# Key norms taken from the unit's own product, preceding tokens on four column groups, and another order of units and gate tiles

### What does this kernel compute?

```python
SEQ, D_MODEL, HEADS, HEAD_DIM = 512, 2048, 8, 128
def l2_normalize(x):
    return x * lax.rsqrt(jnp.sum(x * x, axis=-1, keepdims=True) + L2_EPS)

def hybrid_layer(x, ...):
    h = rms_norm(x, attn_norm)
    proj = h @ w_in          # q|k|v (3*1024), z, a, b, LRU x, LRU y, two merge gates (2*2048)
    o_gdn = gated_deltanet_branch(qkv, z, a, b, ...)
    o_lru = rglru_branch(xb, yb, ...)
    merged = sigmoid(gate_gdn) * (o_gdn @ w_branch_gdn) + sigmoid(gate_lru) * (o_lru @ w_branch_lru)
    x = x + merged @ w_out
    h = rms_norm(x, mlp_norm)
    return x + square(relu(h @ w_up)) @ w_down     # d_ff = 8192

def gated_deltanet_branch(...):
    qkv = silu(causal_depthwise_conv(qkv, conv_w))  # width 4, over tokens
    q, k = l2_normalize(q), l2_normalize(k)
    ...
def gated_delta_rule_chunked(q, k, v, g, beta):
    g = jnp.cumsum(g, axis=-1)
    k_beta, v_beta = k * beta[..., None], v * beta[..., None]
    decay = jnp.where(causal, jnp.exp(g[..., :, None] - g[..., None, :]), 0.0)
    lower = jnp.where(strict, (k_beta @ k.T) * decay, 0.0)
    t_inv = inverse(eye + lower)
    u, w = t_inv @ v_beta, t_inv @ (k_beta * jnp.exp(g)[..., None])
    ...
```

### What does the change do?

The keys are stored without their norm. A unit takes the squared norms from the diagonal of its own product of keys with keys, applies their reciprocal with beta to the columns of the triangular matrix, and takes the root (a power of 0.5 on GpSimd) for the values. Beta is no longer loaded in a broadcast form. The tokens before a query tile's own (32 columns of them now, 64 before) are multiplied on four column groups instead of two, once in every two pieces. The units share the time as 1.3, 1.2, 1.2, 1.2, 1.1, 0.9, 0.6, 0.5 instead of equally. Gate tile g0 moves from the segment of x4 x5 to that of x6 x7, and the first half of g1 from that of x6 x7 to the one behind.

```diff
-    ("x4 x5", "-g7 g0"),
-    ("x6 x7", "g1-"),
-    ("", "-g1 g2 g3 l0 l1 l2 l3"),
+    ("x4 x5", "-g7"),
+    ("x6 x7", "g0"),
+    ("", "g1 g2 g3 l0 l1 l2 l3"),
...
+UNIT_SHARES = (1.3, 1.2, 1.2, 1.2, 1.1, 0.9, 0.6, 0.5)
...
-CONV_AT = {"k": (0, 0.8, 1.8, 3.0, 4.6, 6.0, 7.4, 9.8, 11.5, 13.0, 14.5), "v": (0, 0.8, 1.8, 3.0, 4.6, 6.0, 7.4)}
+CONV_AT = (0, 0.8, 1.8, 3.0, 4.6, 6.0, 7.4)
...
# GpSimd
+                    elif job == "invert" and stage == 2:
+                        sc = sc_of[:, index % 2]
+                        pool.wait_ge(k_squares, index + 1)
+                        nc.gpsimd.tensor_tensor(sc[:, 9, :], sc[:, 8, :], halves4[:, :], ALU.pow).then_inc(k_norms, 1)
...
# TensorE, direct(n)
-                if kind == "q":
-                    parts.append((own_f, 0, norm_bank("q", index)))
...
+                if n in BEFORE_OF:
+                    bank = norm_bank("q", index)
+                    for piece in (BEFORE_OF[n], n):
+                        for j, (m, k0, _, _) in enumerate(PIECES[piece]):
+                            rows = slice(k0 % 4 * NBW, (k0 % 4 + 1) * NBW)
+                            mm = nc.tensor.matmul(ps[rows, bank, :], own_f[:, k0, 0:NBW],
+                                                  raw(piece)[:, j * HALF:(j + 1) * HALF], start=k0 < 4, stop=k0 >= count - 4)
+                        if piece != n:
+                            mm.then_inc(piece_done[piece % DONE], 1)
...
-                    elif job == "conv" and stage == 7 and TILES[index][0] == "k":
-                        for c in range(CHUNKS):
-                            mm = nc.tensor.matmul(ps[:, norm_bank("ss", K_TILES.index(index)), c:c + 1], th_t[:, c * P:(c + 1) * P], ones[:, 0:1],
-                                                  start=True, stop=True)
...
-                    elif job == "conv" and stage == 9 and TILES[index][0] == "k":
-                        for c in range(CHUNKS):
-                            mm = nc.tensor.matmul(ps[:, norm_bank("rb", K_TILES.index(index)), c * P:(c + 1) * P], rs_t[:, c:c + 1].to_broadcast([P, P]), ident[:, :],
-                                                  start=True, stop=True)
...
# ScalarE, conv
-                    run(th_t[:, :], s_t[i % S_RING][:, :], ACT.Square).then_inc(sq_ready, 1)
...
-                    run(rs_t[:, :], ps[:, norm_bank("ss", n), 0:CHUNKS], ACT.Sqrt, bias=eps4[:, :]).then_inc(rs_ready, 1)
...
# VectorE, conv
-                    nc.vector.reciprocal(rs_t[:, :], rs_t[:, :]).then_inc(rr_ready, 1)
...
-                    tt(s_k[:, :], s_k[:, :], ps[:, norm_bank("rb", n), :], ALU.mult).then_inc(k_scaled, 1)
...
# VectorE, invert
-                    ts(sc[:, 6, :], b_col, 0.5, None, ALU.mult)
...
-                    tt(e_g[:, :, :], decay[:, :, :], b_bc[:, :, :], ALU.mult).then_inc(coef_done, 1)
+                    tt(decay[:, :, :], decay[:, :, :], all_heads(causal[:, :]), ALU.mult).then_inc(coef_done, 1)
...
-                    tt(lt[:, :, :], bank4(B_XT), e_g[:, :, :], ALU.mult).then_inc(lt_ready, 1)
+                    chain.then(tt(xts[:, :, :], bank4(B_XT), all_heads(ident[:, :]), ALU.mult))
+                    tt(lt[:, :, :], bank4(B_XT), decay[:, :, :], ALU.mult).then_inc(kk_read, 1)
+                    chain.then(nc.vector.tensor_reduce(sc[:, 8, :], xts[:, :, :], mybir.AxisListType.X, ALU.add))
+                    ts(sc[:, 8, :], sc[:, 8, :], 4 * L2_EPS, 0.25, ALU.add, ALU.mult).then_inc(k_squares, 1)
+                    dve.wait_ge(k_squares, u + 1)
+                    chain.then(nc.vector.reciprocal(sc[:, 6, :], sc[:, 8, :]))
+                    chain.then(stt(out=sc[:, 6, :], in0=sc[:, 6, :], scalar=0.25, in1=b_col, op0=ALU.mult, op1=ALU.mult))
+                    if last:
+                        tt(attn[:, :, :], decay[:, :, P - TO:P], per_head(sc[:, 6, :], TO), ALU.mult)
+                    else:
+                        tt(sc[:, 3, :], sc[:, 3, :], sc[:, 6, :], ALU.mult)
+                    dve.wait_ge(kk_read, u + 1)
+                    tt(lt[:, :, :], lt[:, :, :], per_head(sc[:, 6, :]), ALU.mult).then_inc(lt_ready, 1)
                     dve.wait_ge(lt_ready, u + 1)
...
-                    tt(rhs[:, :, :], bank4(B_XT), per_head(sc[:, 6, :]), ALU.mult).then_inc(vt_used, 1)
+                    dve.wait_ge(k_norms, u + 1)
+                    tt(rhs[:, :, :], bank4(B_XT), per_head(sc[:, 9, :]), ALU.mult).then_inc(vt_used, 1)
```

More of the change, by code:

```diff
@@ L77 @@
 LAND, DONE = 5, 4
-ABW = 32
+ABW = NBW = 32
 GROUP, GROUPS_LAND = 2, 4
@@ L251, in build_schedule @@
         if kind in "kv":
-            conv_read = put("conv", m, max(end, conv_read), CONV_AT[kind])[5]
+            conv_read = put("conv", m, max(end, conv_read), CONV_AT)[5]
         elif kind == "x":
@@ L266, in build_schedule @@
     first_at, last_at = cum[tick_of[spans[0][1]]] + 16.0, cum[merge - 4] - UNITS_END
-    starts = [next(at for at in range(len(cum)) if cum[at] >= first_at + u * (last_at - first_at) / UNITS)
+    starts = [next(at for at in range(len(cum))
+                   if cum[at] >= first_at + sum(UNIT_SHARES[:u]) * (last_at - first_at) / sum(UNIT_SHARES))
               for u in range(UNITS + 1)] + [merge - 4]
@@ L291 @@
 FOLD_TILES = [m for m, t in enumerate(TILES) if t[0] not in WIDE]
-K_TILES = [m for m in CONV_TILES if TILES[m][0] == "k"]
 X_TILES = [m for m, t in enumerate(TILES) if t[0] == "x"]
@@ L303, in is_direct @@
     return direct.pop()
+Q_PIECES = [n for n, piece in enumerate(PIECES) if TILES[piece[0][0]][0] == "q"]
+BEFORE_OF = dict(zip(Q_PIECES[1::2], Q_PIECES[0::2]))
 SPLITS = [n for n in range(len(PIECES)) if not is_direct(n)]
@@ L348, in norm_uses @@
                 keys.append(("decay", stage))
-            elif job == "conv" and TILES[index][0] == "k" and stage in (7, 9):
-                keys.append(("ss" if stage == 7 else "rb", K_TILES.index(index)))
             elif job == "qnorm" and stage == 2:
@@ L393, in build_program @@
         half_ba, half_bx = sb("half_ba", [P, HEADS]), sb("half_bx", [P, HEADS])
+        halves4 = sb("halves4", [P, GH])
         half_gn, nsp2, nsp4 = sb("half_gn", [P, 1]), sb("nsp2", [P, HEADS]), sb("nsp4", [P, HEADS])
-        eps, eps4, eps4q = sb("eps", [P, 1]), sb("eps4", [P, 1]), sb("eps4q", [P, 1])
+        eps, eps4q = sb("eps", [P, 1]), sb("eps4q", [P, 1])
         lam = sb("lam", [P, 6, HEADS])
@@ L401, in build_program @@
         r_col = sb("r_col", [P, 2])
-        r_bef, r_bcol = sb("r_bef", [P, 2, TO]), sb("r_bcol", [P, 1])
+        r_bef, r_bcol = sb("r_bef", [P, P // NBW, NBW]), sb("r_bcol", [P, 1])
         own_sum = sb("own_sum", [P, 2, COLS])
@@ L412, in build_program @@
         w_ga, w_gx = sb("w_ga", [P, 2, P]), sb("w_gx", [P, 2, P])
-        sc_of = sb("sc", [P, 2, 8, GH])
+        sc_of = sb("sc", [P, 2, 10, GH])
         with ExitStack() as unit_inputs:
-            ks, vs, g_bc, b_bc = [sb(n, [P, GH, P], where=unit_inputs) for n in ("ks", "vs", "g_bc", "b_bc")]
+            ks, vs, g_bc, unused_bc = [sb(n, [P, GH, P], where=unit_inputs) for n in ("ks", "vs", "g_bc", "unused_bc")]
         x1 = sb("x1", [P, KT, TO])
@@ L430, in build_program @@
                 y_t, th_t = [sb(n, [P, T], where=both) for n in ("y_t", "th_t")]
-                rs_t = sb("rs_t", [P, CHUNKS], where=both)
                 s_t = [sb(f"s_t{k}", [P, T], where=both) for k in range(S_RING)]
@@ L461, in build_program @@
         kv_dram = nc.dram_tensor("kv_scratch", (2 * HEADS, P, T), F32, kind="Internal").ap()
-        gb_dram = nc.dram_tensor("gb_scratch", (4 * HEADS, T), F32, kind="Internal").ap()
+        g_dram = nc.dram_tensor("g_scratch", (HEADS, T), F32, kind="Internal").ap()
         w_loaded = [sem(f"w_loaded{s}") for s in range(LAND)]
@@ L481, in build_program @@
         ab_act, ab_dve, ab_t, ab_tok = sem("ab_act"), sem("ab_dve"), sem("ab_t"), sem("ab_tok")
-        gb_stored = sem("gb_stored")
+        g_stored = sem("g_stored")
         lam_act, lam_dve = sem("lam_act"), sem("lam_dve")
         dve_chain, act_chain, pool_chain = sem("dve_chain"), sem("act_chain"), sem("pool_chain")
-        y_ready, th_ready, s_ready, sq_ready = sem("y_ready"), sem("th_ready"), sem("s_ready"), sem("sq_ready")
-        ss_done, rs_ready, rr_ready, k_scaled = sem("ss_done"), sem("rs_ready"), sem("rr_ready"), sem("k_scaled")
-        rb_done, q_sum_ready = sem("rb_done"), sem("q_sum_ready")
+        y_ready, th_ready, s_ready = sem("y_ready"), sem("th_ready"), sem("s_ready")
+        k_squares, k_norms = sem("k_squares"), sem("k_norms")
+        q_sum_ready = sem("q_sum_ready")
         kv_stored = [sem(f"kv_stored{k}") for k in range(S_RING)]
@@ L491, in build_program @@
         q_th_ready, qss_done, q_root_ready, q_ready = sem("q_th_ready"), sem("qss_done"), sem("q_root_ready"), sem("q_ready")
-        gb_in, kv_in, lru_w_in = sem("gb_in"), sem("kv_in"), [sem(f"lru_w_in{n}") for n in range(2)]
+        g_in, kv_in, lru_w_in = sem("g_in"), sem("kv_in"), [sem(f"lru_w_in{n}") for n in range(2)]
```

(63 more changed lines are left out.)

19 lines of the change are left out of this document (removed).

### Where does the old version spend its time?

How to read it: one execution, slowest core, us unless ns; L and a number is a source line. 1 busy time by engine, 2 the same in 40 slices (tenths; PEclk the granted TensorE clock), 3 DMA queues, 4 the chain that set the end, 5 groups by cost and what they waited for, 6 DMA issues and landing times.

```text
span 1040.4 us, 13988 instructions; the slowest of 8 cores (1034.6 to 1040.4 us)
## 1 busy us (share of the span) xinstructions
PE 882.2 (85%) x5802; PEld 480.7 (46%) x5802; DVE 390.2 (38%) x687; ACT 255.1 (25%) x380; POOL 17.3 (2%) x48
## 2 busy tenths in 40 slices
PE   6998999999999999999999998676666666666676
PEld 5677877766565576766764434121221211111122
DVE  5778575665565767666655201000000000000001
ACT  5655233332131244433433201111111100000000
POOL 2000000000000000000000000000000000000000
PEclk9999999999999999999999999999999999999999
DMA  9763377558786767858899999999999999999995
GB/s 262 225 180 108 96 192 177 182 147 242 175 235 165 202 163 216 227 162 224 272 330 342 323 300 343 340 345 333 344 346 327 341 346 340 336 345 344 332 345 212
DMA packets 69647, 272.15 MB, mean 262 GB/s; under 512 B 8624, under 2 KB 27056, under 8 KB 47824
## 3 DMA queue, kind: packets, MB, share of 16 engines
q1 hardware_dynamic: 68240, 266.99, 81.9%
q0 software_dynamic: 1344, 4.26, 1.0%
HBM read 266.45 MB, written 4.78 MB: 261 GB/s over the span
## 4 chain that ended last, share of the span: by engine, by line
PE 47%; DMA 42%; DVE 7%; issue 1%; ACT 1%; SPq 0%; DVEq 0%; ACTq 0%
PE ps L827 21%; DMA w_more<-w_stream_in 19%; DMA w_raw<-w_stream_in 16%; PE ps L856 12%; PE ps L863 5%; DMA w_late<-w_stream_in 5%; PE ps L868 4%; DMA w_early<-w_stream_in 3%; DVE y_t L1334 1%; DVE w_lo L1325 1%; PE ps L1008 1%; PE ps L1025 1%; PE ps L1021 1%; DVE act L1682 1%; DVE rstd L1695 1%
## 5 line engine op out<-in xcount | busy, mean ns | idle before, releaser
L827 PE MATMUL ps<-act,w_hi 128*128 128x512 f32 x768 | 259.1, 419 | 12.3 <-DVE act L1682 8.6
L827 PEld LDWEIGHTS ps<-act,w_hi 128*128 128x128 f32 x768 | 140.7, 193 | 56.1 <-issue 20.0
L1661 DVE TENSOR_TENSOR x<-x,ps 128x256 f32<-128x256 f32 x8 | 3.4, 421 | 413.3 <-PE ps L863 413.3
L827 PE MATMUL ps<-act,w_lo 128*128 128x512 f32 x384 | 154.2, 402 | 0.0
L856 PE MATMUL ps<-w_raw,own_f 128*64 128x512 f32 x416 | 99.9, 600 | 0.0
L856 PE MATMUL ps<-w_more,u_f 128*64 128x512 f32 x256 | 62.6, 605 | 34.0 <-DMA w_more<-w_stream_in 34.0
L827 PEld LDWEIGHTS ps<-act,w_lo 128*128 128x128 f32 x384 | 73.6, 192 | 17.6
L856 PE MATMUL ps<-w_more,gate 128*64 128x512 f32 x224 | 55.4, 605 | 24.6 <-DMA w_more<-w_stream_in 24.6
L856 PE MATMUL ps<-w_raw,gate 128*64 128x512 f32 x192 | 47.7, 605 | 23.6 <-DMA w_raw<-w_stream_in 23.6
L1240 ACT ACTIVATE own_sum<-ps 128x512 f32<-128x512 f32 x16 | 9.5, 597 | 228.1 <-PE ps L856 228.1
L1325 DVE TENSOR_TENSOR w_lo<-w_raw,w_hi 128x1024 fp32r<-128x1024 f32 x41 | 50.1, 1222 | 37.7 <-ACT w_hi L1074 37.2
(11 more groups left out here) (277 smaller groups left out, 1017.1 us busy)
## 6 DMA issues: line engine op xcount, KB each, us to landing
w_more<-w_stream_in SPq DMA_DIRECT2D x80, 1024.0 KB, 9.2
w_raw<-w_stream_in SPq DMA_DIRECT2D x125, 512.0 KB, 7.3
w_raw<-w_stream_in SPq DMA_DIRECT2D x57, 1024.0 KB, 9.1
w_late<-w_stream_in SPq DMA_DIRECT2D x20, 1024.0 KB, 9.3
w_early<-w_stream_in SPq DMA_DIRECT2D x20, 512.0 KB, 6.9
w_early<-w_stream_in SPq DMA_DIRECT2D x10, 1024.0 KB, 9.4
kv_scratch<-s_t POOLq DMA_DIRECT2D x16, 256.0 KB, 5.3
x_raw<-x_t_in SPq DMA_DIRECT2D x3, 1024.0 KB, 15.9
```

Of the source, the lines that this page charges most:

```text
L827: mm = nc.tensor.matmul(ps[:, bank, :], wt[:, SPLIT_INDEX[n] % SPLIT, w], a[:, k, :], start=first and kk == 0 and i == 0, stop=last and kk ...
```

### How long did it take before?

| | before |
|---|---|
| time, median of 3 runs | 1048.5 us (1047.16 to 1048.75) |
| profiled execution, span of the slowest core | 1040.4 us |
| spans of the 8 cores | 1034.6 to 1040.4 us |
| TensorE products busy | 882.2 us (85%) |
| VectorE busy | 390.2 us (38%) |
| ScalarE busy | 255.1 us (25%) |
| read from HBM | 266.45 MB |

### Faster or slower?

Change in run time: -0.36%.

| | before | after |
|---|---|---|
| time, median of 10 runs | 1048.62 us | 1045.16 us |
| ratio of after to before | | 0.9964 (95% interval 0.9953 to 0.9975) |
| profiled execution, span of the slowest core | 1040.4 us | 1044.3 us |
| spans of the 8 cores | 1034.6 to 1040.4 us | 1031.3 to 1044.3 us |
| TensorE products busy | 882.2 us | 865.9 us |

The account below looks back on a forecast made before the run. TensorE bounds the kernel to about 510 us, then saturated DMA engines. Savings of 20.8, 7 and 7 us less 12 us of gate-tile bytes give -23 us; 2 us for VectorE leaves -21 us: 1027 us, range 1018 to 1038.

Parts of the forecast that it names:

- VectorE's chain: Inversion steps of the two short units: 0.42 and 0.71 us on VectorE per step fill the time; TensorE will wait there.
- Two limits in turn, and the end as opening plus bytes: Whole kernel: TensorE hardly idle to about 510 us, DMA saturated later; TensorE time saved before the ring fills freely counts fully.
- Four column groups for the preceding tokens, 7 us of TensorE: The 32 products of the preceding tokens, about 14 us, take half on four column groups: 7 us saved.
- The key norms, 20.8 us of TensorE: Key norms' products, 9.8 and 7.9 us busy, and the 3.1 us wait for their reciprocal go: 20.8 us saved.
- The longer part on VectorE, 2 us: Between key products and first inversion step: about 2.2 us net more per unit, mostly hidden, costing 2 us in all.
- the rival's 3 us in each of eight units: Longer chain exposed in every unit, plus 1.2 us at ten steps in both short ones: 48 us, 1073 us; slower 0.04.
- The shares, no gain of their own: Unequal time shares of the eight units: the forecast's sum has no term for them.
- The gate tiles, 5 us of cost (12 less 7): Eight pieces moved behind the ring's opening: 7 us of TensorE less before it, 4.2 MB more behind it, 12 us.

### Why was the prediction wrong?

The forecast was 1027 us, 21 us less than before; measured were 1045.16 us, 3.5 us less (ratio 0.9964).

**The main cause: a wait for the keys and values that the forecast did not have.** The change gives the last two of the eight units 0.6 and 0.5 of an equal share of the time. There TensorE reached the product of the keys with themselves, with which a unit begins, 4 to 5 us after the load of its keys and values could be issued, and the load takes longer than that: 11.6 us at most, in a saturated stream. TensorE stood for 8.3 and 5.1 us, the ring stayed full, the DMA engines fell to 0.67 and 0.49 of a stretch where all time is theirs, and the clock to half speed for a while. With a second buffer for the keys and the loads issued earlier, all else as changed, the kernel took 1028.27 us (ratio 0.9819, interval 0.9746 to 0.9892; 0.985 against the undisturbed runs of the kernel before). So the wait is about 12 us of the 17.5 us that the forecast missed. The same edit on equal shares brought nothing (ratio 0.9981 against 0.9988), so it is the short units that need it. The forecast took the short units as a question of VectorE's chain alone; it never looked at what a unit must wait for before it begins. The trace of before had it: 10.5 to 13.7 us from load to key product, in units of one length, so a unit of half the length has about half of that (an estimate; 3.8 and 4.9 us were measured).

**Two limits in turn, and the end as opening plus bytes.** The forecast wrote the end as the moment at which the ring of weight buffers can fill freely (the opening, read as the first load of grouped pieces) plus the bytes still to come. This way of counting was right, but its two halves fared differently. To the opening the terms came to 33 us (20.8, 7 and 7, less 2), and it came 31.1 us earlier; that this is so near is luck, as the terms below missed in both directions and the unequal shares, counted as nothing, made up for them. From the opening to the end the forecast had 12 us more and 35.0 us more were measured; with the wait above gone (the second key buffer, in another series) it was 551 to 556 us on the eight cores instead of 565 to 574 us. In the two pairs of kernels that differ in the gate tiles alone and have no stall, the time from the opening to the end is longer by nearly the 12.3 us of the 4.2 MB: 11.5 us with equal shares, 10.9 us with unequal shares and a second key buffer. The Trainium skill, page "DMA: Bandwidth & Descriptors", section "Queues, rings and completion order", says that on each DMA engine descriptors are taken in ring order; the trace agrees: values issued behind the pieces at 488.7 us came in 11.6 us later, while the median over the loads of the values was 5.3 us.

**Four column groups for the preceding tokens, 7 us of TensorE.** Right in the products themselves. Their 64 records are busy 8.6 us (7.5 and 1.1 us in two groups), 0.134 us a record; on two groups the records of own tiles took 0.240 us (96.1 us for 400), 15.4 us for 64. That is 6.8 us.

**The key norms, 20.8 us of TensorE.** The products and their wait are gone, but only part of it became time. With the shares and gate tiles of before, so with this step and the column groups alone, the kernel took 1033.13 us (ratio 0.9868), and the opening came 9.2 us earlier, not the 27.8 us that the two steps were to save. Up to the opening TensorE's busy time fell by 18.6 us (483.1 to 464.5 us) where the forecast had 24.7 us: products overlap, so that a group's own busy time is more than what its removal saves, and the remaining own tiles' products took longer (0.247 against 0.238 us a record; behind a wait of 2.7 us the granted clock was 0.91 from 420 to 440 us, where it had been 1.00). TensorE's idle time rose by 9.4 us (18.5 to 27.9 us) where it was to fall by 3.1 us: 7.3 us went into waits for the masked inversion products on VectorE (9.0 against 1.7 us), and about 5 us into waits at the start, for the activations (10.1 against 8.6 us) and the split weights (7.1 against 3.8 us). Why the start became slower was not tried.

**The longer part on VectorE, 2 us.** Its length was nearly right, 2.7 us a unit where the forecast had 2.2 us; its price was too small where the units are equal, the 7.3 us above. It was not the rival's 3 us in each of eight units either: it showed in the last four, with 1.7 to 2.9 us. In the kernel after, whose early units are longer, the waits for the masked products are 0.8 us up to the opening and 4.7 us behind it, where they cost little beside saturated DMA engines. So the shares and the key norms belong together, and the forecast priced them one by one.

**The shares, no gain of their own.** Wrong. They move unit work of TensorE behind the opening. With the second key buffer, equal shares put the opening at 489.55 us and the time at a ratio of 0.9981; unequal shares put it at 470.38 us and the ratio at 0.9819 (0.985 against undisturbed runs). Of the 19.2 us, 11.2 us are products of TensorE that now come behind the opening and 8.0 us are waits. This gain, some 13 us of time, is of the same size as the stall that the same shares caused, and hid it from a look at the times alone.

**The gate tiles, 5 us of cost (12 less 7).** The bytes were right, the 7 us were not a constant: moving them brought the opening forward by 2.6 us with equal shares, where TensorE's wait on VectorE in that stretch grew from 1.7 us with the gate tiles there to 4.4 us without them, and by 10.6 us with unequal ones. The cost was 9.2 us in the first case; in the second none could be measured. One reason for the small 2.6 us can be read from the traces and was not tried in a run: the load queue works in order, and in front of the first grouped pieces it waits for the buffer of the last LRU weights. With the gate tiles moved this held the opening for 12.2 us after the pieces' own buffers had been read, with the gate tiles in their old segments for 4.0 us (equal shares in both).

### What carries over to other kernels?

Before shortening a repeated stage, list what each turn needs to begin, not only what it does: the time from "buffer free" to "data needed" shrinks with the stage, the load does not, and it grows where the DMA engines are saturated (11.6 us here, against a median of 5.3 us). A freed buffer (here that of the broadcast beta) was well spent on that load. Look also at what stands in the load queue ahead of the first load that a saturated stretch needs, since a small load that waits there holds back all behind it. Where a kernel turns from bound by an engine to bound by bytes, write its end as the moment of the turn plus the bytes behind it, and read both from the trace of every variant; the time alone can hide a gain and a loss of one size.

### What did the runs show of the hardware that was not expected?

A wait of 8.3 us left more behind than itself. The granted clock was 0.70 in the 10 us around it and 0.79 in the next, and the product right behind it ran at half speed (2.08 us against 1.05 us for eight records); with the wait gone the clock was 1.00 in both. The Trainium skill, page "TensorE: Matmul & The Clock Gate", section "What's actually happening", names the two states, 1.2 GHz when idle and 2.4 GHz when busy, as a gate on the clock that activity opens; the trace agrees in the two durations.

The power of 0.5 on GpSimd took 1.02 us for 128x4 values (8.2 us for eight), against 0.17 us for operations on as many values on VectorE. Here it stood on no chain: no wait of any engine names it.
